# Projection order and gate placement ahead of the attention rounds in a two-layer hybrid decoder step

**Profiler page.** One profiled execution on the slowest core, in us unless ns is written; L12 is line 12 of the kernel. 1 busy time (PEld: TensorE's weight loads), 2 busy tenths in 40 slices (PEclk: granted clock), 3 DMA queues, 4 the chain that ended last, 5 costly groups with the idle time before them and its releaser, 6 DMA issues.

```text
span 2509.9 us, 39245 instructions
## 1 busy us (share of the span) xinstructions
PE 2445.2 (97%) x15554; PEld 2345.7 (93%) x15554; DVE 1149.4 (46%) x2269; ACT 542.0 (22%) x1353; POOL 694.8 (28%) x566
## 2 busy tenths in 40 slices
PE   8999999999999999999999999999999999999997
PEld 7967889999999999999998778899999999999997
DVE  6767545433333333333557775534333333333335
ACT  4045643300000000000220556413000000000002
POOL 4311113232323323233333111122332332323321
PEclk9989999999999999999998999999999999999998
DMA  4200102111111111111122001111111111111112
GB/s 177 85 28 18 43 21 76 51 51 51 42 44 48 42 50 42 44 48 42 51 88 85 26 18 43 49 48 59 51 42 42 49 42 50 42 42 50 42 51 78
DMA packets 47235, 128.77 MB, mean 51 GB/s; under 512 B 4288, under 2 KB 21888, under 8 KB 46336
## 3 DMA queue, kind: packets, MB, share of 16 engines
q1 hardware_dynamic: 38416, 110.77, 12.9%
q10 hardware_dynamic: 8720, 16.62, 1.8%
HBM read 116.04 MB, written 13.37 MB: 52 GB/s over the span
## 4 chain that ended last, share of the span: by engine, by line
PE 93%; DVE 4%; ACT 1%; issue 1%; DMA 1%; POOL 0%; DVEq 0%; ACTq 0%
PE acc L781 16%; PE acc L782 15%; PE acc L783 15%; PE pair_a L781 8%; PE pair_a L782 8%; PE pair_a L783 8%; PE single L781 3%; PE single L783 3%; PE single L782 3%; PE single L954 1%; PE pair_a L898 1%; PE pair_b L931 1%; PE pair_a L975 1%; PE pair_b L781 1%; PE pair_b L783 1%
## 5 line engine op out<-in xcount | busy, mean ns | idle before, releaser
L781 PE MATMUL acc<-h_hi,w_hi 128*128 128x384 f32 (+1 forms) x1936 | 641.5, 331 | 21.8 <-POOL w_lo L737 11.9
L782 PE MATMUL acc<-h_lo,w_hi 128*128 128x384 f32 (+1 forms) x1936 | 630.0, 325 | 0.0
L783 PE MATMUL acc<-h_hi,w_lo 128*128 128x384 f32 (+1 forms) x1936 | 628.5, 325 | 0.0
L733 POOL TENSOR_TENSOR w_hi<-w_raw,const 128x32 fp32r<-128x32 f32 x186 | 52.9, 285 | 1751.7 <-DMA w_raw<-units 1744.4
L737 POOL TENSOR_TENSOR w_lo<-w_raw,w_hi 128x1024 fp32r<-128x1024 f32 x186 | 449.1, 2414 | 15.5
L781 PEld LDWEIGHTS acc<-h_hi,w_hi 128*128 128x128 f32 x1936 | 368.3, 190 | 36.6 <-issue 15.1
L782 PEld LDWEIGHTS acc<-h_lo,w_hi 128*128 128x128 f32 x1936 | 368.6, 190 | 0.6
L783 PEld LDWEIGHTS acc<-h_hi,w_lo 128*128 128x128 f32 x1936 | 368.5, 190 | 0.0
L781 PE MATMUL pair_a<-h_hi,w_hi 128*128 128x384 f32 (+1 forms) x896 | 302.4, 338 | 2.9 <-POOL w_lo L737 2.9
L782 PE MATMUL pair_a<-h_lo,w_hi 128*128 128x384 f32 (+1 forms) x896 | 299.8, 335 | 0.0
L783 PE MATMUL pair_a<-h_hi,w_lo 128*128 128x384 f32 (+1 forms) x896 | 299.0, 334 | 0.0
(11 more groups left out here) (251 smaller groups left out, 4008.2 us busy)
## 6 DMA issues: line engine op xcount, KB each, us to landing
w_raw<-units SPq DMA_DIRECT2D x186, 512.0 KB, 3.4
park<-x ACTq DMA_DIRECT2D x2, 2112.0 KB, 6.4
x<-park ACTq DMA_DIRECT2D x2, 2112.0 KB, 8.7
y_t<-x SPq DMA_DIRECT2D x4, 768.0 KB, 3.5
rope<-tables SPq DMA_DIRECT2D x2, 1056.0 KB, 7.5
s<-state_in ACTq DMA_DIRECT2D x4, 512.0 KB, 4.8
state_s<-s SPq DMA_DIRECT2D x2, 1024.0 KB, 7.2
x<-x_t SPq DMA_DIRECT2D x2, 768.0 KB, 6.0
```

What stands on the lines that cost most here:

```text
L733: nc.gpsimd.tensor_tensor(w_hi[s][:, 0:SUB], w_raw[s][:, 0:SUB], c_("ones")[:, 0:SUB], ALU.mult)
L781: nc.tensor.matmul(out, wh, hi, start=first, stop=False)
L782: nc.tensor.matmul(out, wh, lo, start=False, stop=False)
L783: return nc.tensor.matmul(out, wl, hi, start=False, stop=last)
```

**Starting point.**

| | before |
|---|---|
| median of 3 runs | 2510.61 us (2509.8 to 2510.89) |
| profiled execution | 2511.7 us, span 2509.9 us |
| TensorE busy | 2445.2 us (97%) |
| VectorE busy | 1149.4 us (46%) |
| ScalarE busy | 542.0 us (22%) |
| GpSimd busy | 694.8 us (28%) |
| mean granted clock of TensorE | 0.985 |

**Task.**

```python
h = rmsnorm(x, norm_attn);  z = h @ w_in
gq, gk, gv, ga, gg, sq, sk, sv = split(z)
g = log_sigmoid(ga @ w_gk2 + b_gk2) / 16            # decay of the GLA state
o = gla(gq / 8, gk, gv, g, S0)                      # S_t = diag(exp g_t) S_{t-1} + k_t^T v_t
o = rmsnorm(o, gla_norm) * silu(gg)
qs, ks = rope(sq), rope(sk)
o_swa = sink_softmax_attention(qs, ks, sv)          # window 128; samples read a cache of 128 keys
x = x + concat(o, o_swa) @ w_o
h = rmsnorm(x, norm_ffn)
x = x + (silu(h @ w_gate) * (h @ w_up)) @ w_down
```

**Modification.** The units of SQ move ahead of the unit of SV. Packing `dq` becomes a step of its own, `pack`, behind the first column tile of SV. The third transpose of SV (`turn_v`) and the transpose of the last keys (`turn_k`) move behind the first scores. Among the pieces of `rest` the three column tiles of GA, the low-rank gate input, go between those of GV, and each tile's two gates come one and two pieces behind it; every GV tile is transposed one piece after its own. The scale that VectorE multiplies SV by is now the kept copy in x. The packing order of the weights on the host follows.

```diff
-U_GK, U_GQ, U_SK, U_SV, U_SQ, U_GQ1, U_GA, U_GV, U_GG, U_WO = 0, 2, 3, 4, 5, 9, 10, 11, 15, 19
+U_GK, U_GQ, U_SK, U_SQ, U_SV, U_GQ1, U_GA, U_GV, U_GG, U_WO = 0, 2, 3, 4, 8, 9, 10, 11, 15, 19
...
-    held = []
-    for u in range(U_SV, U_GQ1):
+    for u in range(U_SQ, U_SV):
         for tt in range(NTT):
-            steps += project(u, tt) + held
-            held = [("turn_v", l, u, tt)] if u == U_SV else []
+            steps += project(u, tt)
         if u == U_SQ:
             steps.append(("caches", l))
-    rest = []
-    for u in range(U_GQ1, U_GG):
-        for tt in range(NTT):
-            rest.append(project(u, tt) + held)
-            held = [("turn_v", l, u, tt)] if u >= U_GV else []
-            if u == U_GA:
-                if tt == 1:
-                    rest[-1] += [("gate", l, 0, 0)]
-                if tt == 2:
-                    rest[-1] = z(u, tt) + [("gate", l, 1, 0)] + take(u, tt)
-            if u == U_GV:
-                rest[-1] += [("gate", l, *((0, 1), (1, 1), (0, 2))[tt])]
-            if u == U_GV + 1 and tt == 0:
-                rest[-1] += [("gate", l, 1, 2)]
-    rest.append(held)
-
-    steps.append(("turn_k", l))
+
+    steps += project(U_SV, 0) + [("pack", l)] + project(U_SV, 1) + [("turn_v", l, U_SV, 0)]
+    steps += project(U_SV, 2) + [("turn_v", l, U_SV, 1)]
+
+
+    order = [(U_GQ1, tt) for tt in range(NTT)]
+    order += [(U_GA, 0), (U_GV, 0), (U_GV, 1), (U_GA, 1), (U_GV, 2), (U_GV + 1, 0), (U_GA, 2)]
+    order += [(U_GV + 1, 1), (U_GV + 1, 2)] + [(u, tt) for u in (U_GV + 2, U_GV + 3) for tt in range(NTT)]
+    rest, late = [], {}
+    for at, (u, tt) in enumerate(order):
+        rest.append(project(u, tt) + late.get(at, []))
+        if u == U_GA:
+            for p in range(PAIRS):
+                late.setdefault(at + 1 + p, []).append(("gate", l, p, tt))
+        if u >= U_GV:
+            late.setdefault(at + 1, []).append(("turn_v", l, u, tt))
+    rest.append(late[len(order)])
...
             steps += [("scores", l, i)] + ([("dec_new", l, i)] if i < 2 else [])
+            if i == 0:
+                steps += [("turn_v", l, U_SV, NTT - 1), ("turn_k", l)]
...
-                    left(act, ("z", l, U_SV, NTT - 1))
...
-                        if u == U_GQ1:
+                        if u == U_SV:
                             dve.wait_ge(kept, l + 1)
-                        scale = (rstds if u < U_GQ1 else x[:, KC - 1, :])[:, cols(tt)]
+                        scale = (rstds if u < U_SK else x[:, KC - 1, :])[:, cols(tt)]
...
+                elif s[0] == "pack":
+
+                    a = NPARAM * l + PO["sink"][0]
+                    link(nc.vector.tensor_scalar(nsink, par[:, a:a + 10], -1.0, None, ALU.mult))
+                    dve.wait_ge(roped, 5 * NTT * (l + 1))
+                    nc.vector.tensor_copy(dq[:].rearrange("p (h n) -> p h n", h=4),
+                                          qs[:, :, SEQ:T]).then_inc(dq_packed, 1)
                 elif s[0] == "scores":
...
                     if i == 0:
-                        a = NPARAM * l + PO["sink"][0]
-                        link(nc.vector.tensor_scalar(nsink, par[:, a:a + 10], -1.0, None, ALU.mult))
-                        dve.wait_ge(roped, 5 * NTT * (l + 1))
                         dve.wait_ge(loaded, 48 * (l + 1))
-                        nc.vector.tensor_copy(dq[:].rearrange("p (h n) -> p h n", h=4),
-                                              qs[:, :, SEQ:T]).then_inc(dq_packed, 1)
```

More of the change, by code:

```diff
@@ L1873, in weight_units @@
     ff = np.concatenate([gu, down], axis=2).reshape(L, FPAIRS * 6, P, UNIT)
-    gk, gq, rest = tiles(gk), tiles(gq), [tiles(w) for w in (sk, sv, sq)]
+    gk, gq, rest = tiles(gk), tiles(gq), [tiles(w) for w in (sk, sq, sv)]
     late = [tiles(w) for w in (ga, gv, gg, wo)]
```

**After the run.** The kernel now needs 1.1% less time.

The changed kernel takes 2483.21 us (median of 4 runs, 2481.66 to 2484.65) against 2510.2 us (4 runs); the ratio is 0.9892, with a 95% interval of 0.988 to 0.9904. That is 27 us or 1.1% less.

A forecast was written before the change was run, and what follows sets the result against it. TensorE, busy 97% of the span, was taken as the bound. Per layer 3.6 + 5 + 4.5 + 2.8 + 1 - 1.3 - 1 = 14.6 us, 29 for both, taken as 26: 2485 us, 8 times in 10 between 2475 and 2499.

The forecast's parts named there:

- wait of 3.6 us per layer: Samples' first scores wait for the packing of dq behind VectorE's last rotary work; all 3.6 us predicted to go.
- a stretch at a granted clock of 0.50: About 12.5 us (128 to 140.5) after the samples' first scores wait; half, about 5 us, predicted to go.
- The new wait for the copy of the values: Copy of the transposed values out of bank 3; predicted as a new wait of 0.8 us.
- the second scores: Samples' second scores, predicted to run faster than VectorE reads them; some 0.5 us more waiting.
- The second stop: Local attention's softmax rounds: probabilities 4.5 us late, then half clock; 4.5 and 2.8 us per layer predicted to go.
- gates in six consecutive rounds: Said to keep VectorE 92% busy (23.8 of 26 us) and make probabilities late; gates in six of eight rounds instead.
- half-clock matmuls behind this wait: After the late probabilities, 18 score and value tiles said to take 5.9 us, against 3.1 us one round later.
- 1 us of waits on the probabilities per layer: In the softmax rounds, perhaps 1 us of waiting predicted to remain after the change.
- The predicted clock gain of 2.8 us per layer: Score and value tiles behind the late probabilities; 2.8 us predicted to go with gates in six of eight rounds.
- ScalarE's 18 stores: Stores of keys and values now ahead of the first exponentials; with VectorE's load, reason to take 26 us, not 29.
- the charge: Lowering of the two-layer gain from 29 to 26 us, for VectorE's load and the stores ahead of the first exponentials.
- the first stop: Samples' first scores, TensorE waiting for dq: 3.6 us of wait and about 5 us of slow clock predicted to go.

**Why the prediction was right, and where it was wrong.**

**Direction and size.** 2485 us were predicted, with a range of 2475 to 2499; 2483.2 us were measured. TensorE sets the time: it did the same matmuls with 15.7 us less idle time and 14.3 us less busy time, the latter from a full clock.

**The main cause: the queries ahead of the values end the wait for the samples' packed queries.** The prediction said that this wait of 3.6 us per layer would go, and with it half of a stretch at a granted clock of 0.50. That held. With the front of the change alone (queries first, early packing) the kernel took 2490.7 us, 19.6 of the 27 us. With the packing made late again, so that TensorE waited 3.56 us, the clock fell back to 0.50 (1.2 GHz) for some 13 us and the kernel took 2497.2 us, 14.0 us more. The same score matmuls take 3.75 us behind the long wait and 1.98 us behind the short one: the wait brings the slow clock, and the work alone does not.

**A term of that stop was too small.** 7.3 us per layer were summed (3.6 + 5 - 1.3); 9.0 and 8.8 us were measured. The clock gave about 5.5 us instead of 5 (an estimate: the 9.0 us less the 3.5 us by which the waits fell). The new wait for the copy of the values was 0.58 us where 0.8 were foreseen. At the second scores the prediction had the sign wrong: it added 0.5 us of waiting there, since faster scores would outrun VectorE, but the wait fell from 1.05 to 0.55 us. TensorE's waits at the two score steps fell from 4.6 to 1.1 us, 3.5 us, where 2.3 were foreseen.

**The second stop: the size was near, the cause was wrong.** Each layer stopped a second time, 4.5 us for the normalised probabilities. The prediction said that gates in six consecutive rounds keep VectorE 92% busy until the probabilities are 4.5 us late, and that spreading them cures it. The new order of the later pieces alone gives 8.5 us, but by where it puts GpSimd's weight splits. Before, the third tile of the low-rank gate input and the first GV unit free their ring slots early, and GpSimd splits the next units at 176 and 201 us, in the middle of the rounds with gates. Its subtraction (2.34 us) holds VectorE's normalising, which takes 3.14 us instead of 1.22; that and a held scan (0.96 us instead of 0.20) make 2.7 of the 4.5 us. The split at 176 us holds three prefix sums of the kernel before, which take 1.06 us in the next round, and two waits of 0.5 and 0.6 us follow:

```profile
176.83 3.93 DVE L1575 TENSOR_TENSOR_SCAN bg<-const,sqt 128x128 f32<-128x128 f32 x3
```

In the changed kernel the gate input's last tile comes later and the loads are issued in order, so GpSimd stands without data until 203.9 us, and both splits run behind the critical round:

```profile
203.93 0.26 POOL L734 TENSOR_TENSOR w_hi<-w_raw,const 128x32 fp32r<-128x32 f32 x1 [52.75 <-DMA w_raw<-units]
```

The old order with these two splits held back, the six gates still in a row, took 2498.5 us, no more than the kernel before with the new order of the later pieces alone (2501.8 us), and its waits for the probabilities fell from 5.4 to 2.1 us per layer, as in the changed kernel. Its stretch from the first values to the linear attention is 123.0 and 121.4 us, against 121.4 and 123.0 us of the changed kernel and 128 us of the kernel before. The new order with one GpSimd operation laid over the same place took 2488.4 us instead of 2483.2. The 92% in the window from 172 to 198 us was partly VectorE standing still: 2.9 us of the 23.82 are the held prefix sums, and with no split in the window the kernel of six gates in a row is busy 22.16 us of 26, 85%. The reading of the half-clock matmuls behind this wait had their time right (5.9 us against 3.1 us) but not their number: they are 24, eight transposes, eight value tiles and eight score tiles, and not 18.

The Trainium skill has the rule for this (SBUF — State Buffer, section "Who interferes with whom"): a VectorE instruction with two SBUF inputs contends with a GpSimd instruction that reads SBUF, and the one that comes second waits for the whole of the other. The trace agrees: the normalising reads two SBUF operands and started 0.3 us behind GpSimd's subtraction. It agrees in the other half too, that an instruction with at most one SBUF input, outside VectorE's two-port modes, does not contend. In the kernel before, timeline of VectorE and GpSimd:

```profile
158.15 2.41 POOL L737 TENSOR_TENSOR w_lo<-w_raw,w_hi 128x1024 fp32r<-128x1024 f32 x1
158.89 1.22 DVE L1618 TENSOR_REDUCE small<-prob 128x4 f32<-128x1024 f32 x1
160.15 0.43 DVE L1619 TENSOR_TENSOR small<-small,par 128x4 f32<-128x4 f32 x1
160.61 0.17 DVE L1620 TENSOR_TENSOR small<-small,par 128x4 f32<-128x4 f32 x1
```

Under GpSimd's subtraction the reduction over 128x1024 keeps its 1.22 us, and the tiny operation with two SBUF inputs takes 0.43 us instead of 0.16: it ends when GpSimd does.

**What should remain.** The prediction left 1 us of waits on the probabilities per layer; 2.1 us remained. The gate's chain through ScalarE stands ahead of the normalising in VectorE's order, where VectorE waits 1.93 us for it in the changed kernel:

```profile
191.67 0.56 DVE L1572 SCALAR_TENSOR_TENSOR sqt<-sqt,tmp_b 128x384 f32<-128x384 f32 x1 [1.93 <-ACT tmp_b L1246]
```

The predicted clock gain of 2.8 us per layer came in layer 0; in layer 1 the clock dipped after the 2.1 us.

**What was held against it.** 3 us were taken off for VectorE's load and for ScalarE's 18 stores ahead of the first exponentials. In the changed kernel TensorE has no wait between the samples' second scores (127.30 us) and the one at 194.9 us: the stores cost nothing there. The closeness of the total is in part luck. The sum before the charge was 29 us: 3.2 us too small for the first stop (14.6 where 17.8 came, both layers) and 2.8 us too large for the second (14.6 where 11.8 came), which nearly cancel and meet the 29.6 us of the traces. With the 3 us taken off it was 26 us, beside 27 us between the medians.

**Left open.** Whether the later transposes of the last values and keys, behind the first scores, bring anything was not tried apart. Why the clock answers differently to waits of about 2 us was not settled either.

**What to carry to other kernels.**

When an operation ahead of a wait lasts longer than its like elsewhere in the trace, ask what another engine was doing in those microseconds before calling the engine overloaded; "busy" counts standing still as well. GpSimd work that only prepares weights can be tied to a later semaphore (here one added wait in the kernel before brought 10 to 12 us and no new wait in TensorE's rounds), so that it does not run over the VectorE steps that TensorE waits for. A short wait of TensorE is to be priced with the clock behind it: here 3.5 us of waits per layer stood for 9 us.

**What the runs showed of the hardware that was not expected.**

Small operations can be held as long as large ones, and having only one SBUF input does not save a copy: in the changed kernel the packing of dq, a copy of 128x128 that took 0.23 us before, takes 2.44 us under a split. It costs nothing there, since it starts 8 us ahead of its reader.

```profile
115.96 2.40 POOL L738 TENSOR_TENSOR w_lo<-w_raw,w_hi 128x1024 fp32r<-128x1024 f32 x1
116.00 2.44 DVE L1588 COPY dq<-qs 128x128 f32<-128x128 f32 x1
```

The same wait does not always cost the same clock. Behind waits of 3.5 us and more in the two stretches the granted clock went to 0.50 every time, but not for as long: some 13 us behind the wait of 3.6 us for the samples' queries in the kernel before, 6 us behind the wait of 4.5 us for the probabilities. What sets the length was not tried apart. Behind 1.82 us it went to 0.60 in one four-microsecond window of layer 0 and stayed at 1.00 in layer 1, in one execution of the old order with one split held (with both held, 0.64 and 1.00); behind 2.12 us in the changed kernel it stayed at 1.00 in layer 0 and fell to 0.68 in layer 1:

```profile
1416.00:1420.00 4.00, 1.88 (x13) 1.40 (x14) 3.90 (x7) 3.26 (x12) 0.00 (x0) 0.90 0.00 0
1420.00:1424.00 4.00, 4.00 (x23) 2.33 (x20) 3.28 (x7) 2.71 (x11) 0.00 (x0) 0.68 0.02 4
```

That is the 1.6 us by which the second stretches of one kernel differ between the layers (121.4 and 123.0 us), and probably a part of the 2 to 4 us by which runs of one kernel differ; only one execution of each kernel has a trace to show it.
